# Gated linear attention inside a two-layer backbone: state products of two heads alternate, level exponents on GpSimd, scores for query columns only

### What is the reference?

```python
def step(state, inp):                     # one chunk of 64 tokens, one direction
    qc, kc, vc, lac = inp
    cum = jnp.cumsum(lac, axis=1)
    o_inter = jnp.einsum('bchk,bhkv->bchv', qc * jnp.exp(cum), state)
    rel = cum[:, :, None] - cum[:, None, :]
    decay = jnp.exp(jnp.where(mask, rel, -jnp.inf))
    att = jnp.einsum('bthk,btshk,bshk->bths', qc, decay, kc)
    o_intra = jnp.einsum('bths,bshv->bthv', att, vc)
    last = cum[:, -1]
    new_state = jnp.exp(last)[..., None] * state + jnp.einsum(
        'bshk,bshv->bhkv', kc * jnp.exp(last[:, None] - cum), vc)
    return new_state, o_inter + o_intra
# run forward and, on flipped tokens, backward; the two outputs are added
```

### What was edited?

The exponents of the levels are issued by GpSimd. The score products have only the 64 query columns of each tile of 128 on the moving side, and only these are copied into `ATT`. Scores and outputs of the two heads that share the partitions are issued in turn, into two banks.

```diff
+            def mm_open(out, lhsT, rhs, start, stop):
+                return nc.tensor.matmul(out, lhsT, rhs, start=start, stop=stop, skip_group_check=True)
...
+            def level_pairs(d, lv):
+
+                a, m = AA[:, lv % 2, :], LEVELS[lv]
+                for p in range(2):
+                    names = [("att", (d, lv), 2 * p + j) for j in range(2)]
+                    bs = [claim(name) for name in names]
+                    for t in range(TT):
+                        c = slice(T * p + 128 * t, T * p + 128 * t + 128)
+                        ins = []
+                        for j in range(2):
+                            x = a[64 * j:64 * j + 64, c]
+                            ins.append(mm(bs[j][:, 64 * t:64 * t + 64], x,
+                                          x.rearrange("p (b u m) -> p b u m", u=2, m=m)[:, :, 1 - d, :], True, True))
+                    for i, name in zip(ins, names):
+                        done(i, name)
+
             for d in range(2):
                 for lv in range(6):
                     pe.wait_ge(sem("level_ready"), 6 * d + lv + 1)
-                    for h in range(GLA_H):
-                        a = AA[:, lv % 2, :]
-                        pairs(("att", (d, lv), h), a, a)
+                    level_pairs(d, lv)
...
-            for h in range(GLA_H):
-                p, r = h // 2, 64 * (h % 2)
-                b = claim(("og", h))
+            for p in range(2):
+                bs = [claim(("og", 2 * p + hh)) for hh in range(2)]
...
-                    mms = [(slice(128 * t, 128 * t + 128), GV[:, t, 128 * h:128 * h + 128],
-                            ATT[:, h, 128 * t:128 * t + 128])]
-                    for c in (2 * t, 2 * t + 1):
-                        for d in range(2):
-                            if has_state[d, c]:
-                                mms.append((slice(64 * c, 64 * c + 64), state(d, p, c)[r:r + 64, :],
-                                            QH[r:r + 64, 2 * d + p, 64 * c:64 * c + 64]))
-                    for j, (cols, a, w) in enumerate(mms):
-                        i = nc.tensor.matmul(b[:, cols], a, w, start=j == 0, stop=j == len(mms) - 1,
-                                             skip_group_check=True)
-                done(i, ("og", h))
+                    for hh, b in enumerate(bs):
+                        h = 2 * p + hh
+                        mm_open(b[:, 128 * t:128 * t + 128], GV[:, t, 128 * h:128 * h + 128],
+                                ATT[:, h, 128 * t:128 * t + 128], True, False)
+                    left = [(c, d) for c in (2 * t, 2 * t + 1) for d in range(2) if has_state[d, c]]
+                    for c, d in left:
+                        ins = [mm_open(b[:, 64 * c:64 * c + 64], state(d, p, c)[64 * hh:64 * hh + 64, :],
+                                       QH[64 * hh:64 * hh + 64, 2 * d + p, 64 * c:64 * c + 64],
+                                       False, (c, d) == left[-1])
+                               for hh, b in enumerate(bs)]
+                for hh in range(2):
+                    done(ins[hh], ("og", 2 * p + hh))
...
+        @block.gpsimd
+        def _(pool):
+            for d in range(2):
+                for k in range(2):
+                    wait_drained(pool, ("cum", d, k))
+            for n in range(12):
...
+                if n < 2:
+                    pool.wait_ge(sem("decayed_keys"), n + 1)
+                else:
+                    pool.wait_ge(sem("level_ready"), n - 1)
+                nc.gpsimd.tensor_tensor(ex[:, :, qh, :], cum[:, :, qh, :], ref, ALU.subtract)
+                nc.gpsimd.tensor_tensor(ex[:, :, 1 - qh, :], ref, cum[:, :, 1 - qh, :],
+                                        ALU.subtract).then_inc(sem("level_exponents"), 1)
...
             def add_scores(n):
+                m, qh = LEVELS[n % 6], 1 - n // 6
+                nb = 64 // m
...
+                mask = mask.rearrange("p (b u m) -> p b u m", u=2, m=m)[:, :, qh, :].unsqueeze(1)
...
-                    drained_by(V_.copy_predicated(ATT[:, h, :].rearrange("p (c t) -> p c t", t=128),
-                                                  mask.unsqueeze(1).to_broadcast([128, TT, 128]),
-                                                  bank(name).rearrange("p (c t) -> p c t", t=128)), name)
+                    drained_by(V_.copy_predicated(
+                        ATT[:, h, :].rearrange("p (t b u m) -> p t b u m", u=2, m=m, b=nb)[:, :, :, qh, :],
+                        mask.to_broadcast([128, TT, nb, m]),
+                        bank(name)[:, 0:256].rearrange("p (t b m) -> p t b m", m=m, b=nb)), name)
...
-            exponents(0)
-            mod(5)
-            exponents(1)
-            mod(6)
+            mod(5, 6)
             decayed(0)
             for n in range(12):
                 if n + 1 < 12:
                     decayed(n + 1)
-                if n + 2 < 12:
-                    exponents(n + 2)
                 add_scores(n)
```

More of the change, by code:

```diff
@@ L1570, in _ @@
             root(PS[:, 0, 0:64], D)
+        @block.gpsimd
[4 more added lines that the diff above has]
+            for n in range(12):
+                d, m = n // 6, LEVELS[n % 6]
+                cum = A_[:, m0 + 1024 * d:m0 + 1024 * d + 1024].rearrange("p (b u m) -> p b u m", u=2, m=m)
+                ex = EX[:, n % 2, :].rearrange("p (b u m) -> p b u m", u=2, m=m)
+                nb = 2 * T // (2 * m)
+                ref = (cum[:, :, 0, m - 1:m] if d == 0 else cum[:, :, 1, 0:1]).to_broadcast([128, nb, m])
+                qh = 1 - d
+                if n < 2:
[5 more added lines that the diff above has]
+                                        ALU.subtract).then_inc(sem("level_exponents"), 1)
         @block.vector
@@ L1786, in _ @@
                 do(V_.tensor_tensor(AA[:, d, :], EX[:, d, :], A_[:, 1024:2048], ALU.mult), "decayed_keys")
[L1790 to L1798, removed]
             def decayed(n):
```

### Where does the old version spend its time?

The page is one execution under the profiler, slowest core; times in us unless marked ns, Lnnn a source line. Parts: engine busy times, 40 slices in busy tenths (PEclk is TensorE's granted clock), DMA queues, the critical chain, the costliest instruction groups (busy, mean ns, idle before and its releaser), DMA issues.

```text
span 2443.2 us, 26243 instructions
## 1 busy us (share of the span) xinstructions
PE 2255.6 (92%) x11072; PEld 1774.0 (73%) x11072; DVE 1376.7 (56%) x1303; ACT 1088.4 (45%) x1039; POOL 0.2 (0%) x4
## 2 busy tenths in 40 slices
PE   5999899799999979867899998999999999899996
PEld 2864675478878859646787877888878787788885
DVE  1415761332232152662787965556879698465696
ACT  2423311332222252242675754445757576444573
POOL 0000000000000000000000000000000000000000
PEclk9997878899999989878899999999999999999998
DMA  8130431422222242202397965666969698466593
GB/s 349 58 117 39 156 121 69 172 87 104 93 97 86 87 155 104 104 1 104 160 370 286 388 244 203 225 224 244 380 266 388 259 395 312 166 217 224 215 384 139
DMA packets 67040, 475.75 MB, mean 195 GB/s; under 512 B 7232, under 2 KB 8384, under 8 KB 9920
## 3 DMA queue, kind: packets, MB, share of 16 engines
q1 hardware_dynamic: 65840, 471.45, 50.6%
q10 hardware_dynamic: 1040, 2.10, 0.2%
HBM read 472.47 MB, written 1.05 MB: 194 GB/s over the span
## 4 chain that ended last, share of the span: by engine, by line
PE 82%; DVE 10%; ACT 4%; issue 2%; DMA 1%; DVEq 0%; ACTq 0%; SPq 0%
PE PS L576 78%; PE PS L865 2%; PE PS L1037 1%; DVE W_LO L1958 1%; DVE AREA L1820 1%; DMA X<-x_dram 1%; ACT W_HI L1208 1%; DVE X L1667 1%; ACT H L1251 1%; ACT AREA L1237 1%; DVE AREA L1658 1%; DVE STAT L1738 1%; DVE H L1624 0%; DVE W_LO L1644 0%; DVE AREA L1747 0%
## 5 line engine op out<-in xcount | busy, mean ns | idle before, releaser
L1958 DVE TENSOR_TENSOR W_LO<-RAW,W_HI 128x2048 fp32r<-128x2048 f32 x336 | 765.2, 2291 | 207.8 <-ACT W_HI L1208 205.8
L1208 ACT ACTIVATE W_HI<-RAW 128x2048 fp32r<-128x2048 f32 x336 | 638.8, 1914 | 235.5 <-PE PS L576 235.5
L576 PE MATMUL PS<-W_HI,XH 128*128 128x512 f32 x1120 | 449.5, 401 | 29.7 <-issue 17.3
L576 PE MATMUL PS<-W_LO,XH 128*128 128x512 f32 x1120 | 441.5, 394 | 0.0
L576 PE MATMUL PS<-W_HI,XL 128*128 128x512 f32 x896 | 355.0, 396 | 0.0
L576 PE MATMUL PS<-AREA_R 128*128 128x512 f32 (+2 forms) x960 | 350.2, 365 | 4.6 <-DVE W_LO L1644 1.8
L576 PE MATMUL PS<-H_R,AREA_R 128*128 128x512 f32 (+2 forms) x760 | 289.3, 381 | 0.0
L576 PEld LDWEIGHTS PS<-W_HI,XH 128*128 128x128 f32 x1120 | 214.0, 191 | 78.1 <-issue 23.8
L1644 DVE TENSOR_TENSOR W_LO<-RAW,AREA_R 128x2048 fp32r<-128x2048 f32 (+2 forms) x54 | 121.1, 2248 | 256.4 <-ACT AREA_R L1268 256.3
L576 PE MATMUL PS<-AREA 64*128 64x128 f32 (+6 forms) x1264 | 220.7, 376 | 32.5 <-issue 12.8
L576 PEld LDWEIGHTS PS<-W_LO,XH 128*128 128x128 f32 x1120 | 214.4, 191 | 43.2
(11 more groups left out here) (199 smaller groups left out, 2068.7 us busy)
## 6 DMA issues: line engine op xcount, KB each, us to landing
RAW<-stream_dram SPq DMA_DIRECT2D x444, 1024.0 KB, 5.4
X<-x_dram ACTq DMA_DIRECT2D x1, 2048.0 KB, 29.1
CONST<-const_dram SPq DMA_DIRECT2D x1, 1633.0 KB, 12.8
RAW<-stream_dram SPq DMA_DIRECT2D x2, 768.0 KB, 9.2
out_dram<-X SPq DMA_DIRECT2D x1, 1024.0 KB, 4.5
PARAM<-param_dram SPq DMA_DIRECT2D x1, 882.5 KB, 4.6
RAW<-stream_dram SPq DMA_DIRECT2D x1, 512.0 KB, 3.6
RAW<-stream_dram SPq DMA_DIRECT2D x1, 128.0 KB, 2.3
```

What stands on the lines that cost most here:

```text
L576: return nc.tensor.matmul(out, lhsT, rhs, start=start, stop=stop)
L1208: nc.scalar.activation(high_part(g, 0, PIECE), slot(n_pre + g), ACT.Copy).then_inc(sem("hi_made"), 1)
L1958: V_.tensor_tensor(low_part(g, 0, PIECE), slot(n_pre + g), high_part(g, 0, PIECE).bitcast(f32), ALU.subtract).then_inc(sem("lo_made"), 1)
```

### What were the times without the change?

| | before |
|---|---|
| median of 3 runs | 2438.09 us |
| lowest, highest | 2438.02, 2443.33 us |
| profiled execution: time, span | 2445.07 us, 2443.2 us |
| mean granted clock of TensorE | 0.941 |
| busy: PE, DVE, ACT, POOL | 2255.6, 1376.7, 1088.4, 0.2 us |
| chain of waits: PE, DVE, ACT | 82%, 10%, 4% |

### What was expected?

VectorE was taken to bound the level loop, TensorE at its low clock the state products. 15 us and 13 us off make 28, a little more for the clock, less for a wait: 2438 to about 2407 us, range 2388 to 2423.

### Faster or slower?

Run time went down by 0.88%.

| | before | after |
|---|---|---|
| median | 2439.72 us | 2417.46 us |
| lowest, highest | 2438.02, 2443.33 | 2414.24, 2423.47 |
| profiled execution: span | 2443.2 us | 2412.7 us |
| mean granted clock | 0.941 | 0.944 |
| busy: PE, DVE, ACT, POOL | 2255.6, 1376.7, 1088.4, 0.2 us | 2223.0, 1355.1, 1088.7, 27.3 us |

The ratio after to before is 0.9912, 95% interval 0.9892 to 0.9931: 22.3 us less between the medians, forecast 31. The two profiled spans lie 30.5 us apart, but at the end of the state products the traces are only 22.9 us apart (380.88 against 357.98); what comes behind is no part of the change, and the profiled execution of before was itself 5.4 us above its median of 2439.7.

The account below looks back on a forecast made before the run.

Parts of the forecast that it names:

- a clock that might recover: State products: a TensorE clock back at 2.4 GHz would give up to 10 us more; the sum counts a little for it.
- What bounds the kernel: VectorE limits the level loop, TensorE the state products; savings in these stretches should reach the end.
- State products: Output stretch: the 112 state instructions halve, the 32 full-height ones stay, 13 us off.
- The overlap: State products: row halves alternating between two heads should overlap, as the U products alternating column halves do.
- the assumed average of 259 ns: State products: 144 instructions in 37.30 us are 259 ns each.
- Level loop: Twelve levels of 5.4 us each fall to 4.2, so 12 x 1.2 = 15 us off.
- a ring of GpSimd, ScalarE and VectorE: Level loop: subtract, exponential, multiply, headed by GpSimd with two buffers; a level takes 2.8 + 1.4 = 4.2 us.
- The offload to GpSimd: Level loop: GpSimd's pair of subtractions takes 2.8 us a level, against 1.4 on VectorE.
- the assumed twice: Level loop: GpSimd takes about 2x VectorE's time for the subtractions, taken from the Trainium skill.
- The exclusion that the prediction assumed: Level loop: GpSimd's pair excludes VectorE's two multiplies while it runs; their 1.4 us add to 2.8.
- The masked copies: Level loop: four copies of 0.72 us each halve their columns; a 256-column copy took 0.43; 1.2 us off a level.
- the 2.6 of the prediction: Level loop, VectorE's work per level: 1.4 us off for subtractions plus 1.2 for copies, leaving about 3.0.

### Why the prediction put the gain 9 us too high

The measured gain is 22.3 us (2439.7 to 2417.5, ratio 0.9912, interval 0.9892 to 0.9931); 31 were forecast, and the time lay inside the range of 2388 to 2423. The main cause of the gain is that the state products of two heads, which lie in different halves of the rows, now overlap on TensorE: 37.8 us became 22.7. The smaller part, 8.8 us, comes from the level loop, and it would be about 10 us larger if the narrowed score products had not gone with a low TensorE clock. The forecast was 28 us from two terms, 15 in the level loop and 13 in the state products, and some 3 more for a clock that might recover.

**What bounds the kernel** was read rightly: VectorE in the level loop (60.4 of 64.7 us busy), TensorE in the outputs. What was saved there reached the end: the trace is 22.9 us ahead when the outputs are done, and the medians differ by 22.3.

**State products: 13 us forecast, 15.1 measured.** The overlap was inferred from the chunk updates, which alternate column halves and ran at 52 ns an instruction while each lasted 372. It held for row halves: the state products went from 214 to 106 ns an instruction, which over 112 of them is 12 us. (Half of 112 at the assumed average of 259 ns would be 14.5 and not 13.) The kernel before with this edit alone took the outputs to 22.2 us and was 12.5 us faster (ratio 0.9946, 0.9925 to 0.9966). With two heads of the same row half in turn, still in two banks, the outputs took 34.6 us and a state instruction 213 ns again. So the halves matter, and about 3 us come with the two banks outside the state products. The clock did not come back: 0.51 in this stretch before, 0.50 after. The bonus for it in the sum was not there.

**Level loop: 15 us forecast, 8.8 measured. This is the step that failed.** The prediction took a level, one of the twelve halving steps of the scores, to be limited by a ring of GpSimd, ScalarE and VectorE at 4.2 us (4.7 measured), and did not price TensorE at its low clock. It is TensorE that holds the loop after the change: busy for 53.0 of 55.9 us, and 46.3 us of the chain of waits there. A round of two levels and a part of the modulation takes it 6.6 us at 2.4 GHz and 12.4 at 1.2 GHz, and the granted clock in the loop fell from 0.87 to 0.68. Narrow products were counted as a saving, on VectorE's side, without a look at what they do to TensorE. With the products 128 columns wide again and all else as changed, the clock in the loop was 0.92, the loop 45.8 us and the kernel 2408.8 us (ratio 0.9844, 0.9818 to 0.9871). That is 8.7 us below the first measurement of the change and 11.1 below a second, at 2419.8. VectorE keeps all its savings in that form, since its copies stay narrow. Taken one after the other, each from one execution: narrow copies with alternating scores brought the loop from 64.7 to 55.6 us, the subtractions on GpSimd to 45.8 (3.8 a level, under the 4.2 forecast), and the narrow products put it back to 55.9.

**The offload to GpSimd: 2.8 us a level assumed, 2.04 to 3.1 measured for the pair.** Its subtraction took 1.04 us where VectorE was idle or copied out of PSUM, against 0.69 on VectorE, so 1.5 times and not the assumed twice. The exclusion that the prediction assumed is there (below). But this term was not what mattered: with the subtractions back on VectorE the changed kernel took 2420.3 us, and its loop grew by 2.8 us only, which is within the spread of its executions. With wide products the same step back costs 9.8 us of loop (2419.7 us against 2408.8, on two chips), some of it perhaps clock, 0.87 against 0.92.

**The masked copies: a saving of 0.29 us each assumed, 14 us over 48; 9.5 measured** (31.1 busy us before, 21.6 after). The assumed 0.43 against 0.72 held for the levels with half-widths of 4 and more, where one copy lasted 0.44 us, but those with half-widths 2 and 1 saved almost nothing (last section). With about 2 us more for the multiplies, which wait for GpSimd now and then, and two of the twelve pairs of subtractions that had run ahead of the loop anyway, VectorE's work in it fell by 1.7 us a level and not by the 2.6 of the prediction. This did not decide the result, as VectorE was idle for 16 us of the loop.

**What stays open.** Narrow and wide products differ in three ways: in columns, in that the narrow ones read single columns or short runs of the moving tensor, and in where the scores lie in PSUM. Which of these goes with the low clock was not tried apart. What speaks for the narrow form as such is that the two went together in every execution: a granted clock of 0.62 to 0.68 in four executions with narrow products, 0.84 to 0.92 in four with wide ones. In the changed kernel TensorE waited once in mid-loop, for 1.55 us, and in the wide form for 1.42; behind that wait the clock was 0.50 with the narrow products and still 1.00 with the wide ones. The level loop of one and the same program also took 55.9, 57.3 and 63.0 us in three executions, at clocks of 0.68, 0.66 and 0.62, and what decides between them was not found.

### What carries over to other kernels?

Products that use half of the rows should be issued in turn with products of the other half; here they went into another bank: that took 40% off a TensorE-bound stretch without touching the arithmetic. Whether the other bank is needed was not tried. Before moving work off the engine that bounds a loop, price the next engine at its low clock as well as at its high one; here TensorE's round of two levels was 6.6 or 12.4 us against 10.8 for VectorE before. A narrower product is worth having only if its instruction gets shorter: these took the same time with 64 columns as with 128 at the high clock, and the loop lost clock with them, so here the copy is best narrowed and the product left wide.

### What did the runs show of the hardware?

**Column count did not set the time of a product with half the rows.** Alternating between row halves at granted clock 1.00, 64 instructions took 3.79 us with 64 columns and 3.84 us with 128, 59 and 60 ns each. Before, with heads in sequence, 32 instructions of 128 columns took 2.82 us, 88 ns each.

**GpSimd and VectorE shut each other out.** In the changed kernel GpSimd's subtractions overlap VectorE's operations with both inputs in SBUF at the first exponents and now and then later. Timeline of GpSimd, then of VectorE:

```profile
261.23 1.49 POOL L1606 TENSOR_TENSOR AREA<-AREA 128x512 f32<-128x512 f32 x1 [260.79 <-DVE AREA L1824]
262.68 1.49 POOL L1607 TENSOR_TENSOR AREA<-AREA 128x512 f32<-128x512 f32 x1
...
267.65 1.04 POOL L1607 TENSOR_TENSOR AREA<-AREA 128x512 f32<-128x512 f32 x1
...
275.64 1.03 POOL L1607 TENSOR_TENSOR AREA<-AREA 128x512 f32<-128x512 f32 x1
...
283.88 1.04 POOL L1606 TENSOR_TENSOR AREA<-AREA 128x512 f32<-128x512 f32 x1 [3.94 <-DVE AREA L1840]
```

```profile
261.09 2.17 DVE L1819 TENSOR_TENSOR AREA<-AREA 128x512 f32<-128x512 f32 x2
263.30 1.95 DVE L1822 TENSOR_TENSOR AREA<-AREA 128x1024 f32<-128x1024 f32 x1
...
276.10 1.12 DVE L1838 TENSOR_TENSOR AREA<-AREA 128x512 f32<-128x512 f32 x1 [0.30 <-DVE AREA L1851]
```

Undisturbed, VectorE's two groups at 261.09 take 1.42 and 1.23 us, its multiply 0.69, and GpSimd's instruction 1.04 (at 267.65 VectorE is idle, at 283.88 it copies out of PSUM). At 275.64 GpSimd came first and took its usual 1.03; VectorE's multiply, issued at 276.10, ended at 277.22, 0.55 us after GpSimd's end at 276.67. One waited for the other whole, where a sharing between the two would have slowed both. The first exponents fit the same: undisturbed, the next instruction starts 0.61 us after the one before on VectorE and 1.00 on GpSimd; laid in turn from 261.09 (0.61, 1.00, 0.61, 1.00, then 1.23) they end at 262.7, 263.3, 264.3 and 265.5, and the rows have 262.72, 263.26, 264.17 and 265.25. The Trainium skill (SBUF — State Buffer, Who interferes with whom) says that a VectorE instruction with two SBUF inputs contends with a GpSimd one that reads SBUF, and that whoever comes second blocks; these rows agree. The Trainium skill (GPSIMD Engine Reference, Engine selection) puts two-input operations at about twice VectorE's time; this trace has 1.04 against 0.69 us, 1.5 times, and the measurement decides.

**Masked copies with runs of one or two elements are slower.** Four copies of 256 columns took 1.43 us for m = 32 to 4 and 2.43 to 2.47 us for m = 2 and 1, 0.36 and 0.61 us of busy time each, also in the last two levels, where GpSimd had finished. VectorE's timeline in the changed kernel for m = 4 and then m = 1, and in the kernel before for m = 2:

```profile
287.11 1.43 DVE L1851 COPY_PREDICATED AREA<-CONST,PS 128x256 f32<-128x256 uint32 x4
...
323.48 2.43 DVE L1851 COPY_PREDICATED AREA<-CONST,PS 128x256 f32<-128x256 uint32 x4 [0.23 <-DVE AREA L1851]
...
296.14 2.56 DVE L1820 COPY_PREDICATED AREA<-CONST,PS 128x512 f32<-128x512 uint32 x4
```

Before, four copies of all 512 columns took 2.55 to 2.60 us at every m, 0.64 us each (a single one lasts 0.72, as consecutive ones overlap). Halving the columns took off 45% where the runs were at least four long, and 5% where they were shorter.
